# Starting an odd recurrent layer tile by tile inside the normalisation that precedes it, with its feature products ahead of its step products

**Profiler page.** How to read it: one execution, slowest core, us unless ns; L and a number is a source line. 1 busy time by engine, 2 the same in 40 slices (tenths; PEclk the granted TensorE clock), 3 DMA queues, 4 the chain that set the end, 5 groups by cost and what they waited for, 6 DMA issues and landing times. The chain is left out here.

```text
span 5080.4 us, 62511 instructions
## 1 busy us (share of the span) xinstructions
PE 4803.1 (95%) x26019; PEld 4080.5 (80%) x26019; DVE 3087.3 (61%) x4731; ACT 1501.2 (30%) x1891; POOL 1538.9 (30%) x873
## 2 busy tenths in 40 slices
PE   5989879999999999999789899799999999999997
PEld 3767778888888888888678699788888888888886
DVE  2151569927888156666657742589368882466666
ACT  0120122224444322222334431212234443222222
POOL 0020222332222365553221200223322223555532
PEclk7989989999999999999889999899999999999999
DMA  7161022334555478888211121223345554688884
GB/s 315 59 235 36 22 83 88 120 125 145 174 174 174 178 266 308 299 303 297 95 42 55 42 80 51 75 75 125 125 141 174 174 174 175 243 312 302 295 293 147
DMA packets 281034, 838.00 MB, mean 165 GB/s; under 512 B 25078, under 2 KB 163574, under 8 KB 220334
## 3 DMA queue, kind: packets, MB, share of 16 engines
q1 hardware_dynamic: 67104, 520.91, 27.3%
q10 hardware_dynamic: 168592, 178.71, 10.7%
q0 software_dynamic: 45056, 134.38, 8.0%
HBM read 677.02 MB, written 156.82 MB: 164 GB/s over the span
## 5 line engine op out<-in xcount | busy, mean ns | idle before, releaser
L2114 POOL TENSOR_TENSOR wL<-raw,wH 128x2048 fp32r<-128x2048 f32 x144 | 668.2, 4641 | 1539.5 <-ACT wH L1820 1539.5
L651 PE MATMUL PS<-hH,wH 128*128 128x512 f32 (+1 forms) x2560 | 963.9, 377 | 27.3 <-POOL wL L2114 26.3
L652 PE MATMUL PS<-hL,wH 128*128 128x512 f32 (+1 forms) x2560 | 960.4, 375 | 0.0
L653 PE MATMUL PS<-hH,wL 128*128 128x512 f32 (+1 forms) x2560 | 958.9, 375 | 0.0
L1820 ACT ACTIVATE wH<-raw 128x2048 fp32r<-128x2048 f32 x272 | 520.6, 1915 | 1021.7 <-PE PS L653 1014.1
L653 PE MATMUL PS<-wH,WL 128*128 128x512 f32 x2048 | 800.7, 391 | 0.0
L1407 DVE TENSOR_TENSOR wL<-raw,wH 128x2048 fp32r<-128x2048 f32 x128 | 293.4, 2292 | 465.4 <-ACT wH L1820 465.4
L651 PEld LDWEIGHTS PS<-hH,wH 128*128 128x128 f32 x2560 | 483.9, 189 | 99.1 <-issue 27.0
L2134 POOL DMA_INDIRECT ubuf<-in_v,idxV x256 | 380.2, 1485 | 563.3 <-DVE acc L1419 517.9
L653 PEld LDWEIGHTS PS<-hH,wL 128*128 128x128 f32 x2560 | 482.9, 189 | 82.5
L652 PEld LDWEIGHTS PS<-hL,wH 128*128 128x128 f32 x2560 | 483.7, 189 | 69.1
(11 more groups left out here) (381 smaller groups left out, 8326.2 us busy)
## 6 DMA issues: line engine op xcount, KB each, us to landing
raw<-in_u SPq DMA_DIRECT2D x128, 1024.0 KB, 6.7
raw<-in_v SPq DMA_DIRECT2D x128, 1024.0 KB, 4.9
expert_acts<-abuf ACTq DMA_DIRECT2D x128, 512.0 KB, 3.2
expert_gates<-wide ACTq DMA_DIRECT2D x64, 1024.0 KB, 6.5
wide<-expert_acts SPq DMA_DIRECT2D x64, 1024.0 KB, 5.8
ring<-in_w_mod SPq DMA_DIRECT2D x48, 1024.0 KB, 9.4
wide<-expert_gates SPq DMA_DIRECT2D x16, 2048.0 KB, 11.2
gb<-expert_gates SPq DMA_DIRECT2D x16, 2048.0 KB, 12.0
```

The lines of the kernel that those rows point to most:

```text
L651: nc.tensor.matmul(out, lhsH, rhsH, start=start, stop=False)
L652: nc.tensor.matmul(out, lhsH, rhsL, start=False, stop=False)
L653: return nc.tensor.matmul(out, lhsL, rhsH, start=False, stop=stop)
L2114: G.tensor_tensor(wL[:, n % NSPLIT, :], raw[:, n % NRAW, :], wH[:, n % NSPLIT, :].bitcast(f32), ALU.subtract).then_inc(lo_u, 1)
```

**Old kernel.**

| what | value |
|---|---|
| time, median of 3 runs | 5082.45 us (5081.28 to 5086.05) |
| the profiled execution | 5082.14 us, span 5080.4 us |
| TensorE busy | 4803.1 us, 95% of the span |
| VectorE busy | 3087.3 us, 61% |
| ScalarE busy | 1501.2 us, 30% |
| GpSimd busy | 1538.9 us, 30% |

**Reference program.**

```python
x = layer_norm(ALPHA * x + gate * f(x * (1 + scale) + shift), g, b)      # after every mixer and every expert layer

# odd mixer, f for layer 1
z, xbc, dt = split(u @ w_in, [D_INNER, D_INNER + CONV_DIM])              # dt: 64 columns, "steps"
xbc = silu(conv(xbc) + conv_b)                                           # "features"
dt = softplus(dt + dt_bias);  a = dt * -exp(a_log)
acum = cumsum(a)                                                         # "decay sums"
s = (C @ B.T) * exp(acum_t - acum_s) * dt                                # needs the decay sums along rows, "decay rows"
```

**Modification.** Both expert layers: the rows of the normalisation are loaded into other memory and two slices before the end. Tile 0, which takes its sum from the gathered experts, gets its statistics and its normalisation before the low part of the last value slice. GpSimd does the multiplication by the first row as well as the addition of the second, for tiles 0 to 3.

First expert layer only: between the tiles of the normalisation VectorE and ScalarE modulate the tiles that are already done, into five separate buffers, and split them. The odd mixer's first feature block starts on three tiles; the step products follow it, the decay sums stand between the two halves of the second feature block, the decay rows behind that block, and the first two feature transposes behind the third.

TensorE's program and two shared definitions (cut):

```diff
...
+    rowsP = [wide[:, 0:D], wide[:, D:2 * D], gate_rows[:, 0, :], gate_rows[:, 1, :]]
     htmp = [f[:, t, :].rearrange("p (k c) -> p k c", k=KD) for t in range(NT)]
+    hodd = [wide[:, (2 + t) * D:(3 + t) * D].rearrange("p (k c) -> p k c", k=KD) for t in range(NT)]
 
...
+    def turned(g, m):
+
+        if g == 0 and m < 3:
+            return (0, 1) if m == 2 else ()
+        return (m - 1,) if 0 <= m - 1 < 5 else ()
...
-                        pe.wait_ge(h_evac_v, at_h[n] + t - 3)
-                        pe.wait_ge(h_evac_a, at_h[n] + t - 3)
-                    b = 2 * ((t + first) % 4)
+                        pe.wait_ge(h_evac_v, at_h[n] + t - (1 if n == 2 else 3))
+                        pe.wait_ge(h_evac_a, at_h[n] + t - (1 if n == 2 else 3))
+                    b = 4 if n == 2 and t == 4 else 2 * ((t + first) % 4)
                     for k in range(KD):
                         last = nc.tensor.transpose(PS[:, b + k // 4, (k % 4) * P:(k % 4 + 1) * P], x[:, t, k * P:(k + 1) * P], ident[:])
                     done(last, ("h", n, t))
-                pe.wait_ge(h_evac_v, at_h[n] + NT)
-                pe.wait_ge(h_evac_a, at_h[n] + NT)
+                if n != 2:
+                    pe.wait_ge(h_evac_v, at_h[n] + NT)
+                    pe.wait_ge(h_evac_a, at_h[n] + NT)
...
+                def step_products():
+
+                    wh, wl = w_dt
+                    for t in range(NT):
...
+                    done(last, ("dt",))
+                    slices[j_dt][1] = split_label[0] = ("dt",)
+
+                def decay_sums():
+
+                    pe.wait_ge(a_ready, 1)
+                    for t in range(NT):
+                        for d in range(2):
...
+                    nc.tensor.matmul(PS[:, 7, 256:512], ones[:], av[:, 0:4].rearrange("p t d h -> p (t d h)"), start=True, stop=True)
+                    last = nc.tensor.matmul(PS[:, 4, 320:384], ones[:], av[:, 4].rearrange("p d h -> p (d h)"), start=True, stop=True)
+                    done(last, ("acum",))
+
+                def decay_rows():
+
+                    pe.wait_ge(piece_rest, AV3)
+                    pe.wait_ge(ac_ready, 1)
...
+                    done(last, ("rows",))
+
...
+                            pe.wait_ge(hs_ready, NT if half else 3)
+                        if q == 1 and half:
+                            decay_sums()
                         c = slice(half * HT, (half + 1) * HT)
...
-                        mm = m - 1
-                        if 0 <= mm < 5:
+                        if g == 0 and m == 0:
+                            step_products()
+                        if g == 0 and m == 1:
+                            decay_rows()
+                        for mm in turned(g, m):
                             qq = g * 6 + mm
                             src = sx[:, mm % 2, :] if mm < 4 else BC[:, 0, :]
...
                                 pe.wait_ge(piece_high, 3)
...
```

VectorE's program (cut; `steps`, `sums`, `rest` and `step_weights` hold the instructions that stood ahead of the feature loop, reading other PSUM banks):

```diff
...
-                V.tensor_tensor(oL[:, :, tt], hT[:, :, tt], oH[:, :, tt].bitcast(f32), ALU.subtract).then_inc(hs_ready, 1)
+                V.tensor_tensor(oL[:, :, tt], hodd[t], oH[:, :, tt].bitcast(f32), ALU.subtract).then_inc(hs_ready, 1)
...
+            def odd_half(t):
+
+                if t == 0:
+                    ve.wait_ge(mod_cols, 2)
+                ve.wait_ge(products, at["h", 2, t])
+                b, g = 5 if t == 4 else 2 * t + 1, int(t > 0)
+                for k in range(4, KD):
+                    last = V.tensor_scalar(hodd[t][:, k, :], PS[:, b, (k - 4) * P:(k - 3) * P], modT[:, 1, 1, k, g:g + 1],
+                                           modT[:, 1, 0, k, g:g + 1], ALU.mult, ALU.add)
+                    if k < KD - 1:
+                        do(last)
+                last.then_inc(h_evac_v, 1)
...
+            def norm_factors(n, i, gated):
+
+                part, evac, count = gated(i)
+                V.scalar_tensor_tensor(halves(x[:, i, :]), halves(x[:, i, :]), ALPHA, part, ALU.mult, ALU.add).then_inc(evac, 1)
+                ve.wait_ge(evac, count)
+                for c in range(2):
+                    do(V.bn_stats(stat[:, 2 * i + c, :], x[:, i, c * 512:(c + 1) * 512]))
+                settle()
+                V.bn_aggr(mv[:, i, :], stat[:, 2 * i:2 * i + 2, :]).then_inc(ln_stats, 1)
...
+                link(V.reciprocal(rstd[:, i:i + 1], rstd[:, i:i + 1]))
+                V.scalar_tensor_tensor(nmr[:, i:i + 1], mv[:, i, 0:1], -1.0, rstd[:, i:i + 1], ALU.mult, ALU.mult).then_inc(ln_factors, 1)
+
+            def norm_last(n, rows):
+
+                t = NT - 1
+                ve.wait_ge(ln_normed, n * NT + NT)
+                link(V.tensor_tensor(x[:, t, :], x[:, t, :], rows[0], ALU.mult))
+                ve.wait_ge(x_tile, (n + 1) * (NT - 1))
+                V.tensor_tensor(x[:, t, :], x[:, t, :], rows[1], ALU.add).then_inc(x_ready, 1)
...
-                    while added < (share + before) // 2:
+                    while added < (HK if hs == 31 else (share + before) // 2):
                         add_expert(added)
                         added += 1
+                    if hs == 31:
+                        ve.wait_ge(rows_loaded, 48 * (2 * l + 2))
+                        ve.wait_ge(acc_done, HK * (l + 1))
+                        norm_factors(2 * l + 1, 0, gated)
                     low(2 * hs + 1)
                     if hs < 31:
...
+                for t in range(1, NT):
+                    norm_factors(2 * l + 1, t, gated)
+                    if l == 0 and t >= 2:
+                        odd_half(t - 2)
+                if l == 0:
+                    ve.wait_ge(products, at["v_end", 0])
+                    tile_low(0)
+                norm_last(2 * l + 1, rowsP)
...
             def odd():
+                tile_low(1)
+                odd_half(3)
+                tile_low(2)
                 weight_low(0)
                 weight_low(1)
-                modulated(2)
-                tile_low(NT - 1)
-                ve.wait_ge(alog_exp, 1)
-                ve.wait_ge(od_consts, 1)
-                ve.wait_ge(band_ready, SELECTORS)
-                V.tensor_reduce(parity[0:96, :], ident96.rearrange("p (q b) -> p b q", b=2), AX, ALU.add).then_inc(piece_rest, 1)
+                odd_half(4)
+                tile_low(3)
+                tile_low(4)
                 fl = lambda z: z[:].rearrange("p t d h -> p (t d h)")
-                ve.wait_ge(products, at["dt",])
-
-                link(V.tensor_tensor(dtc[:].rearrange("p t d h -> p t (d h)"), PS[:, 0, 0:NT * 64].rearrange("p (t n) -> p t n", t=NT),
-                                     brow[:, 0, :].unsqueeze(1).broadcast_to([P, NT, 64]), ALU.add))
...
@@ -1503,15 +1575,22 @@
                                 if j < D_CONV - 1:
                                     link(ins)
                             ins.then_inc(conv_done, 1)
-                        mm = m - 1
-                        if 0 <= mm < 5:
+                        if g == 0 and m == 0:
+                            steps()
+                            weight_low(2)
+                            sums()
+                        if g == 0 and m == 1:
+                            rest(0)
+                            rest(1)
...
```

ScalarE's and GpSimd's programs (cut; `steps` and `decays` hold what stood ahead of the feature loop):

```diff
...
+            def normalise(n, t):
+
+                act.wait_ge(ln_stats, n * NT + t + 1)
+                S.activation(rstd[:, t:t + 1], mv[:, t, 1:2], ACT.Sqrt, bias=eps[:, 0:1]).then_inc(dev_ready, 1)
+                act.wait_ge(ln_factors, n * NT + t + 1)
+                S.activation(x[:, t, :], x[:, t, :], ACT.Identity, bias=nmr[:, t:t + 1], scale=rstd[:, t:t + 1]).then_inc(ln_normed, 1)
...
                         high(NU_T + 2 * hs)
+                    if hs == 29:
+                        act.wait_ge(wf_ready, l * 32 + 30)
+                        load_norms(2 * l + 1, rowsP[0], rowsP[1])
+                    if hs == 31:
+                        normalise(2 * l + 1, 0)
                     high(NU_T + 2 * hs + 1)
                     if hs < 31:
                         weigh_high(hs + 1)
-                act.wait_ge(acc_done, HK * (l + 1))
-                load_norms(2 * l + 1, rowsP[0], rowsP[1])
-                layer_norm(2 * l + 1)
+                for t in range(1, NT):
+                    normalise(2 * l + 1, t)
+                    if l == 0:
+                        if t >= 2:
+                            tile_high(t - 2)
+                        if t < NT - 1:
+                            odd_half(t - 1)
 
...
             def odd():
                 weight_high(0)
                 weight_high(1)
...
-                tile_high(NT - 1)
...
                 act.dma_start(brow[:].rearrange("p a n -> p (a n)"), a["odd_rows"].partition_broadcast(P)).then_inc(odd_loaded, 16)
                 act.dma_start(cw[:], a["conv"]).then_inc(odd_loaded, 16)
+                tile_high(3)
...
+                for t in range(NT - 1):
+                    pool.wait_ge(ln_normed, n * NT + t + 1)
```

(130 more changed lines are left out.)

64 lines of the change are left out of this document (18 added, 46 removed).

**Effect.** Run time stayed within half a per cent, down by 0.48%.

The changed kernel takes 5059.53 us (median of 5 runs, 5055.48 to 5063.79), against 5086.05 us for the kernel before (median of 5 runs, 5081.28 to 5087.56; the three runs given with its profile are among them). The ratio is 0.9952, with a 95% interval of 0.9941 to 0.9962: faster by 26.5 us, or 0.5%. The profiled execution has a span of 5057.8 us, against 5080.4 us.

What follows compares the result with a forecast made beforehand. The prediction took TensorE to set the pace almost everywhere, so the change matters only where TensorE waits. Gains of 19 + 7 = 26 us gave a forecast of 5056 us, between 5043 and 5068 us.

Steps and rivals of the forecast that it cites:

- 19 between the layers: Between the layers: interleaving normalisation, modulation and splitting, and moving features ahead, gain 19 us, taken between 10 and 30 us.
- 7 at the end: Last normalisation, where nothing hides it: tile 0 and VectorE's multiplications leave, so the last tile is done 7 us earlier.
- 10 us with the clock low: Between the layers: if step products stay at the low clock they take about 25.6 us; the transition gains about 10 us.
- 30 us with it high: Between the layers: if features lift the clock and it holds, step products take about half; gain about 30 us.
- a 4.4 us wait: Behind the step products: TensorE's wait of 4.4 us would be filled by moving features ahead.
- The early start: Between the layers: with interleaving, the first feature block starts near 2521 us; step products had started at 2533.6 us.
- the tile-by-tile chain: Between the layers: estimate putting the first feature block near 2521 us, the last split tile near 2525 instead of 2535.9 us.
- most of the wait for the decay sums: Between the layers: moving features ahead would also fill most of TensorE's wait for the decay sums; no separate size given.
- VectorE's work fall from 5.8 to 4.65 us a tile: Last normalisation: without its multiplication VectorE needs about 4.65 us a tile instead of 5.8, four tiles from about 5044.5 us.
- The rival, contention: Eight tiles each losing GpSimd's 4.7 us to VectorE: 38 us lost against 26 gained, 5094 us; chance of slower 0.03.

**Why the prediction was right, and where its reasons were not.**

**The main cause.** The gain of 26.5 us (5086.05 to 5059.53 us) lies in two stretches. "Between the layers" runs from the end of the first expert layer's last value product to ScalarE's copy of the odd mixer's fourth feature block: 113.7 us before, 95.7 us changed. "The end" runs from the end of the second expert layer's last value product to the end of the span: 27.8 us before, 18.1 us changed. It has three parts, read by putting them back one after the other, each time on top of the last, with one profiled execution for each kernel. The largest, 12.4 us, is what now happens ahead of the last low part: the last gathered expert, the load of the rows and tile 0.

- Finishing the gathered experts ahead of the last low part, so that the rows of the normalisation are loaded and tile 0 is done while TensorE still multiplies, gives 9.5 us at the end of the kernel (27.6 us with the old end of the expert layer, 18.1 us changed) and 2.9 us between the layers (98.6 to 95.7 us). With the rows and tile 0 alone put back and the last expert still early, the end was 21.7 us. This part costs 0.7 us of TensorE's time in each layer.
- The new order, the interleaving and the five separate buffers together, with the normalisation left as before, take the stretch between the layers from 113.7 to 104.7 us: 9.0 us. No run takes the buffers back alone.
- GpSimd's multiplications take it from 104.7 to 98.6 us, 6.1 us more, and give about 1 us at the end (28.6 to 27.6 us). Taken back alone they cost 5.1 us between the layers and 1.2 us at the end, and that last part lies behind VectorE's last addition, for a reason that stays open.

At the end of the kernel order and interleaving, which don't act there, give -0.8 us (27.8 to 28.6 us), with a load of rows that landed 0.9 us later. In all 18.1 us are gained between the layers and 9.8 us at the end.

**The sum.** 26 us were predicted, 19 between the layers and 7 at the end, with a time of 5056 us, counted from 5082.45 us, and a range of 5043 to 5068 us; the kernel took 5059.53 us. The direction, the range and the two places were right. The two terms measured 18.1 and 9.8 us before the 0.7 us that each layer lost. Of the 18.1 us, 14.0 us are the earlier start of the odd mixer (40.7 to 26.7 us behind the last value product), 5.3 us are shorter step products (25.8 to 20.5 us), and features and decay work take 1.2 us more than before. That 19 us came so near is partly luck. It was set between 10 us with the clock low and 30 us with it high, and neither end follows from the prediction's own figures: its start was 12.6 us earlier and a 4.4 us wait was to go, which is more than 10 us together, and half of 25.6 us of step products is 12.8 us, not the 20 us between the two ends.

**The clock.** The prediction left open whether features in front would lift the clock for the step products and set a value between the two cases. It was between: with features running from 2525.55 us the granted clock rose from 0.50 (1.2 GHz) to 1.00 (2.4 GHz) at 2530.2 us, the first 5.7 us of the step products kept it, then it fell to 0.50 while TensorE stayed busy; they took 20.5 us. With the step products first they ran at 0.50 throughout (0.50 over 25 us of them), and the stretch was 7.8 us longer, 103.5 against 95.7 us. Of these 7.8 us, 3.7 us are a later start (the step products wait for all five tiles, the features for three), 5.3 us the step products' own length (25.8 instead of 20.5 us), and features and decay work give 1.2 us back.

**The early start was put down to the wrong cause.** The prediction credited the interleaving of normalisation, modulation and splitting. With every tile's statistics, factors and normalising put ahead of the modulation, the odd mixer's first product came 23.9 us behind the last value product instead of 26.7 us, and the kernel was no slower (5056.78 us). The interleaving costs about 2 us here, 93.6 against 95.7 us to the fourth feature block. ScalarE's modulation of tile 0 waited 8.49 us for TensorE, the square root of tile 2 stood behind it in ScalarE's program, and VectorE idled 7.52 us for that root; with the modulation moved behind, it waited 0.36 us. The step that failed is the tile-by-tile chain: it came out near the measured start (2521 us, 28.1 us behind the last value product, against 26.7 us), but named a part as its cause that lengthens it. The start comes earlier from 40.7 to 34.9 us by interleaving, order and buffers, to 30.2 us by GpSimd's multiplications and to 26.7 us by the early rows, experts and tile 0. Of the order's share a run shows 3.7 us: step products first, which need all five tiles, start 30.4 us behind the last value product. The wait that ends last at the start is for VectorE's split of the first feature weights, which takes 2.88 us and stands behind the third tile's split; what moving it would bring is not shown.

**Hiding the decay work gave nothing.** The prediction counted the 4.4 us wait behind the step products, and most of the wait for the decay sums, as filled. In the trace of the kernel before these are one wait, TensorE's 4.44 us ahead of the decay sums; no other stands between them and the first feature block:

```profile
2563.81 4.48 PE L785 MATMUL PS<-av,tri 128*128 128x32 f32 x20 [4.44 <-DVE av L1469]
```

That wait did go. But where TensorE had waited 1.90 us ahead of the first feature transpose and not at all ahead of the second, it now waits 1.65 and 5.78 us. Its timeline in the changed kernel, at the first two feature transposes, reads

```profile
2578.74 0.74 PE L882 MATMUL PS<-ident,EP 128*128 128x128 f32 x5 [1.65 <-ACT pieces L2044]
2585.26 1.33 PE L882 MATMUL PS<-ident,EP 128*128 128x128 f32 x5 [5.78 <-ACT EP L2068]
```

The second transpose needs ScalarE's activation of the second block, and ScalarE has the decay rows, three exponentials, a logarithm and three table loads of 1.28 us ahead of it in its program. With the step products first the fourth block came 47.3 us behind the end of the steps, as in the kernel before (47.3 us), although sums and rows stood among the features.

**The end was right for a wrong reason.** The prediction had VectorE's work fall from 5.8 to 4.65 us a tile, four tiles from 5044.5 us on, and the last tile done 7 us earlier. Tile 2 did begin 4.7 us behind tile 1, but tiles 3 and 4 each began 6.2 us behind the tile ahead of them, since VectorE's factor instruction, usually 0.16 us long, took 1.6 to 1.7 us in three tiles, until GpSimd's running instruction ended. The four tiles took 23.3 us, not 18.6 us. What gained was the start: 13.6 us ahead of the end of the last value product instead of 6.1 us before and the 8.1 us predicted, because tile 0 was done and VectorE no longer idled 5.45 us ahead of it (5.99 us, put down to the load of the rows, with the old end of the expert layer). A start 5.5 us earlier than predicted and four tiles 4.7 us slower nearly cancel; that the term came out near 7 us is luck. VectorE's last addition came 8.5 us earlier (22.0 to 13.5 us behind the last value product), and 1.3 us lie behind it, which the prediction did not have. With the multiplications back on VectorE its last addition ended 13.4 us behind the last value product, with them on GpSimd 13.5 us.

**The rival, contention, was there and small.** It was priced at 38 us if every tile lost both of GpSimd's passes. In the two normalisations it shows as three factor instructions of 1.6 to 1.7 us at the end of the kernel and two of 0.34 and 0.36 us between the layers, in that kind of instruction alone. The three at the end are 4.5 us too long in all, and VectorE's last addition came no sooner than with the multiplications on VectorE. In the three kernels where VectorE multiplies, the one before among them, none of the 20 factor instructions took over 0.17 us. The Trainium skill's page "SBUF — State Buffer" (section "SBUF: two separate sides") says that GpSimd and a VectorE instruction with two SBUF inputs take one shared pair of ports in turn, each for its whole length, if the GpSimd instruction reads SBUF; the one that starts first holds it. The trace agrees: the factor instruction reads two SBUF operands of one element, took 1.73 us and ended at 5037.19 us, where GpSimd's instruction ended at 5037.18 us; statistics (one SBUF input) and the addition of a PSUM operand kept their 1.29 and 1.22 us beside it.

**What to carry to other kernels.**

Before interleaving a new stage into an old one, look on every engine for a wait that the new stage brings in front of work that the old stage still needs; here one modulation ahead of one square root idled VectorE for 7.52 us. Where a stage's start hangs on a small load, ask what the load itself waits for: adding the last expert earlier, with 1 MB of rows let in before VectorE needed them, was worth more at the end (9.5 us) than all work taken off VectorE (about 1 us). When work goes to GpSimd, count VectorE's instructions that read two SBUF operands, however small, in the tiles beside it.

**What the runs showed of the hardware that was not expected.**

- A granted clock can fall while TensorE is never idle: in the changed kernel products of 64 columns stood 0.11 us apart at 1.00 and 0.21 us apart at 0.50, and the clock went from the first to the second 5.7 us into an unbroken row of them.
- A VectorE instruction on one element per partition took 1.73 us beside a GpSimd instruction of 2.39 us, eleven times its usual 0.16 us.
